# A two-layer gMLP and RG-LRU trunk: V weights kept for two stages, seven ring banks, a last block that stays on chip

**Trace summary.** How to read it: one execution, slowest core, us unless ns; L and a number is a source line. 1 busy time by engine, 2 the same in 40 slices (tenths; PEclk the granted TensorE clock), 3 DMA queues, 4 the chain that set the end, 5 groups by cost and what they waited for, 6 DMA issues and landing times.

```text
span 964.7 us, 15010 instructions; the slowest of 8 cores (958.0 to 964.7 us)
## 1 busy us (share of the span) xinstructions
PE 805.5 (83%) x4716; PEld 465.1 (48%) x4716; DVE 596.7 (62%) x879; ACT 504.2 (52%) x779; POOL 376.1 (39%) x324
## 2 busy tenths in 40 slices
PE   1889999488888799899878899799978987698592
PEld 1434477233333376565334477465334465455262
DVE  1346652256777863546788773545798773568764
ACT  4223421345767844345757854435656753567831
POOL 2014441114456543013565652113456653024471
PEclk9999999799999999999999999999999999799796
DMA  9998999999965789886878679786879558300015
GB/s 185 223 156 123 158 175 204 162 213 157 160 97 77 130 153 166 178 117 86 133 155 152 97 147 177 162 127 92 141 134 173 81 95 159 105 1 2 0 67 196
DMA packets 108333, 128.18 MB, mean 133 GB/s; under 512 B 2656, under 2 KB 101856, under 8 KB 108256
## 3 DMA queue, kind: packets, MB, share of 16 engines
q0 software_dynamic: 82976, 83.63, 61.2%
q1 hardware_dynamic: 25280, 43.60, 14.7%
HBM read 194.06 MB, written 16.78 MB: 219 GB/s over the span
## 4 chain that ended last, share of the span: by engine, by line
PE 41%; DVE 25%; issue 11%; DMA 11%; ACT 8%; POOL 3%; DVEq 1%; ACTq 0%; SPq 0%; POOLq 0%
PE ps L685 10%; PE ps L663 9%; DMA stg<-a_pk 8%; DVE XC L1091 7%; PE ps L726 5%; DVE THI L1122 5%; PE ps L704 5%; PE ps L652 5%; DVE GU L1063 4%; PE ps L696 3%; DVE TH L1059 3%; PE ps L642 2%; DMA x<-xa 2%; ACT TH L869 1%; DVE TG L1107 1%
## 5 line engine op out<-in xcount | busy, mean ns | idle before, releaser
L663 PE MATMUL ps<-hTA,stg 128*128 128x512 bf16 x1024 | 242.7, 390 | 25.0 <-DVE TH L1070 15.7
L663 PEld LDWEIGHTS ps<-hTA,stg 128*128 128x128 bf16 x1024 | 99.6, 100 | 149.1 <-issue 46.7
L652 PE MATMUL ps<-stg,hTA 128*128 128x512 bf16 x512 | 123.4, 394 | 25.1 <-DMA stg<-a_pk 24.5
L1091 DVE SCALAR_TENSOR_TENSOR XC<-ps,par_sb,XC 128x511 f32<-128x511 f32 x144 | 107.5, 747 | 38.1 <-ACT halo L891 27.5
L589 POOL TENSOR_TENSOR vn<-TH,GU 128x512 bf16<-128x512 f32 x64 | 89.3, 1396 | 75.8 <-DVE TH L1070 73.2
L685 PE MATMUL ps<-stg,vn 128*128 128x256 bf16 x1024 | 114.4, 273 | 0.9 <-POOL vn L589 0.9
L519 POOL DMA_DIRECT2D stg<-a_pk x64 | 59.2, 925 | 141.9 <-PE ps L652 96.7
L685 PEld LDWEIGHTS ps<-stg,vn 128*128 128x128 bf16 x1024 | 100.1, 98 | 14.9 <-issue 1.1
L1021 DVE BATCH_NORM_STATS2 stats<-vn 128x6 f32<-128x512 bf16 x64 | 43.7, 691 | 96.1 <-ACT vn L858 96.0
L858 ACT ACTIVATE vn<-ps 128x512 bf16<-128x512 f32 x64 | 37.6, 592 | 115.6 <-PE ps L652 115.5
L696 PE MATMUL ps<-hTB,winB 128*128 128x512 bf16 x384 | 90.9, 380 | 4.7 <-DVE hTB L957 4.7
(11 more groups left out here) (98 smaller groups left out, 1136.4 us busy)
## 6 DMA issues: line engine op xcount, KB each, us to landing
stg<-a_pk POOLq DMA_DIRECT2D x64, 1024.0 KB, 13.1
xa<-x SPq DMA_DIRECT2D x48, 512.0 KB, 7.9
stg<-b_out POOLq DMA_DIRECT2D x12, 768.0 KB, 9.9
x<-xa SPq DMA_DIRECT2D x16, 512.0 KB, 8.4
out<-xa SPq DMA_DIRECT2D x16, 512.0 KB, 3.1
winB<-b_in POOLq DMA_DIRECT2D x4, 1536.0 KB, 38.5
ws_raw<-a_w_s SPq DMA_DIRECT2D x1, 512.0 KB, 22.6
bs_b<-a_b_s SPq DMA_DIRECT2D x1, 512.0 KB, 25.1
```

What stands on the lines that cost most here:

```text
L652: ins = e.matmul(b[:, :], lhsT=hTA[:, dk, j * 128:(j + 1) * 128], rhs=wt[:, dk, :], start=(dk == 0), stop=(dk == 7))
L663: ins = e.matmul(b[:, :], lhsT=wt[:, h, dk, n0:n0 + 128], rhs=hTA[:, dk, :], start=(dk == 0), stop=(dk == 7))
L1091: ins = e.scalar_tensor_tensor(out=XC[m % 2][:, sh:512], in0=ps[m % 2][:, 0:512 - sh], scalar=par[:, P_CW + t * 12 + c:P_CW + t * 12 + c + 1],
```

**Starting point.**

- time, median of 3: 968.35 us
- profiled execution's own time: 966.31 us
- its span, slowest core: 964.7 us (cores 958.0 to 964.7)
- busy TensorE / VectorE / ScalarE / GpSimd: 805.5 / 596.7 / 504.2 / 376.1 us
- mean granted TensorE clock: 0.948 to 0.953 of full speed
- DMA moved: 128.18 MB, mean 133 GB/s

**Computes.**

```python
def rms_norm(x, w): return x * rsqrt(mean(x*x) + 1e-6) * w
# layer A (w_in 1024 x 6144, w_out 2048 x 1024)
u, v, g = split(rms_norm(x, w0) @ w_in, 3)
v = layer_norm(gelu(v)).reshape(S // 128, 128, 8, 256)
s = einsum('gts,nsgc->ntgc', tril(w_s), v) + b_s
x = x + (gelu(u) * s * silu(g)) @ w_out
# layer B (w_in 1024 x 3072, 12 heads of 128, w_out 1536 x 1024)
xb, g = split(rms_norm(x, w1) @ w_in, 2)
xc = causal_conv4(xb)
r, i = sigmoid(xc @ ga + ba), sigmoid(xc @ gx + bx)      # per head
log_a = -8 * r * softplus(-lam); a = exp(log_a)
h = scan(h_t = a_t * h_(t-1) + sqrt(1 - a*a) * i * xc)
x = x + (h * silu(g)) @ w_out
out = rms_norm(x, wf)
```

**Patch.**

- V's four weight chunks are loaded once for stages 0 and 1, into buffers over winB1 to winB3 and yTB (`vw`); winB1 to 3 are loaded once V of stage 1 is through with them. For stages 2 and 3 V streams as before.
- On the load queue, x of block 1, the residual quarter and `nfw` wait until V of stage 0 is done; in stage 1 the x loads of block 2 and the quarters wait for V too.
- Before the last stage the ring has seven banks (ps1 to ps7) and the convolution only ps0; in stage 4 it is as before.
- B's tiles move to other slots, spaced by two under V and by three under U/G (in stage 3 tighter at the end); scan and product come one slot earlier.
- a squared is a second Exp on ScalarE (`k2`), not a GpSimd product, up to tile 35; six AT buffers in stage 4.
- Block 3's x1 stays in `xa`: its scaled copy goes to `xs3`, it is not spilled, and the residual is added to it in place. Block 2's residual is read into `rt`. Block 3's norm goes in two halves, the first before the stage boundary.
- Block 3's output products for channel blocks 0 to 5 come inside stage 4 as eight units (`P`), added on their own; 6 to 11 stay at the end.

```diff
-XLOADS = [("A", 0), ("A", 1), ("A", 2), ("R", 0), ("A", 3), ("R", 1), ("R", 2), ("R", 3)]
+XLOADS = [("A", 0), ("A", 1), ("A", 2), ("R", 0), ("A", 3), ("R", 1), ("R", 2)]
-X_K = (7, 10, 13, 16, 18, 20, 22, 24, 26, 28, 30, 32)
+X_K = (7, 9, 11, 13, 15, 18, 21, 24, 27, 30, 33, 35)
+X_K_LAST = (7, 9, 11, 13, 15, 17, 19, 22, 25, 27, 29, 31)
+TAIL = 4 * SLOTS + 2
-        return 4 * SLOTS + 7 + m - ALONE
+        return TAIL + m - ALONE
-SCAN_AT = tile_slots(4, 5)
-Y_AT = tile_slots(5, 6)
+SCAN_AT = tile_slots(4, 4)
+Y_AT = tile_slots(5, 5)
+    return SLOTS * (tb + 2) + (OB_K[i] if tb < 2 else i // 2)
+HALF = 6
+PART_AT = by_slot((TAIL + (10, 11, 12, 12, 13, 13, 14, 14)[i], i) for i in range(8))
+NSQ_AT = norm_slots((25, 26, 27, 28), (0, 0, 1, 1), (-4, -3, 0, 0))
+NSC_AT = norm_slots((30, 30, 31, 31), (3, 3, 4, 4), (-2, -2, 0, 0))
+NT_AT = norm_slots((32, 32, 33, 33), (5, 5, 6, 6), (0, 0, 1, 1))
...
-WIN_AT = {33: 0, 41: 1, 47: 2, 55: 3}
+WIN_AT = {33: 0, 43: 1, 47: 2, 51: 3}
...
+    vw = [Region(at).take("vw%d" % i, [128, 8, 512], BF16)
+          for i, at in enumerate([win_at + 12288 * k for k in (1, 2, 3)] + [yTB_at])]
+    rt = [Region(hTA_at).take("rt0", [128, 2, D], F32), Region(biasT_at).take("rt1", [128, 2, D], F32)]
+    xs3 = Region(vn_at).take("xs3", [128, 4, D], F32)
...
-    bank_of = {u: ps[2 + i % 6] for i, u in enumerate(units)}
-    before_of = {u: units[i - 6] for i, u in enumerate(units) if i >= 6}
+        b = 1 + i % 7 if i < mixed else 2 + (i - mixed) % 6
+    def x_bank(m):
+        return ps[0] if m < ALONE else ps[m % 2]
...
+            else:
+                w.wait_ge(s_V, 16 * (s + 1))
             if s < 3:
                 for j in range(4):
...
                     load("A", s + 1, j)
+            if s < 2:
+                load_quarter(s, 0)
...
+            if s < 3:
                 for q in range(4):
                     spill(s, q)
...
         def load_winB(i):
+            if i >= 1:
+                w.wait_ge(s_V, 16 + 4 * i)
...
-        for n in range(3):
-            load_chunk(n)
+        for i in range(2):
+            load_vw(i)
...
-        load_chunk(3)
+        for i in range(2, 4):
+            load_vw(i)
+        for n in range(4):
+            load_chunk(n)
...
-            if m >= 2:
-                w.wait_ge(s_cv, m - 1)
+            if m >= 1:
+                w.wait_ge(s_cv, m if m <= ALONE else m - 1)
...
+            if m < ALONE:
+                if m >= 2:
+                    w.wait_ge(s_b, m - 1)
+                e.activation(out=aq_buf(m)[:, :], in_=at_buf(m)[:, :], func=AF.Exp,
+                             scale=k2[:, c:c + 1], bias=k2[:, c:c + 1]).then_inc(s_a2, 1)
...
-        for part in ((0, 9), (9, 10), (10, 11), (11, 12)):
+        for part in ((HALF, 9), (9, 10), (10, 11), (11, 12)):
```

More of the change, by code:

```diff
@@ L81 @@
 GB_AT = tile_slots(3, 4)
-SQ_AT = by_slot((x_slot(m + 2 - m % 3) + 1 if m >= ALONE else x_slot(m | 1) + 4, m) for m in range(NB))
-SCAN_AT = tile_slots(4, 5)
-Y_AT = tile_slots(5, 6)
+SQ_AT = by_slot((x_slot(m + 2 - m % 3) + 1 if m >= ALONE else x_slot(m | 1) + 3, m) for m in range(NB))
+SCAN_AT = tile_slots(4, 4)
+Y_AT = tile_slots(5, 5)
 G_END = x_slot(NB - 1) + 6
 OB_K = (9, 9, 11, 11, 13, 13, 15, 15)
-OB_AT = by_slot((SLOTS * (tb + 2) + OB_K[i], (tb, i)) for tb in range(3) for i in range(8))
@@ L90 @@
[L90 to L100, removed]
+def ob_slot(tb, i):
+    return SLOTS * (tb + 2) + (OB_K[i] if tb < 2 else i // 2)
@@ new lines, with norm_slots @@
+OB_AT = by_slot((ob_slot(tb, i), (tb, i)) for tb in range(3) for i in range(8))
+HALF = 6
+PART_AT = by_slot((TAIL + (10, 11, 12, 12, 13, 13, 14, 14)[i], i) for i in range(8))
+FSQ_AT = by_slot((ob_slot(tb, 7) + 1 + j // 2, (tb, j)) for tb in range(3) for j in range(4))
+FMS_AT = {ob_slot(tb, 7) + 2: tb for tb in range(3)}
+FSC_AT = by_slot((ob_slot(tb, 7) + 4 + j, (tb, j)) for tb in range(3) for j in range(4))
+def norm_slots(a, b, b_last):
+    return by_slot([(SLOTS * (tb + 1) + b[j], ("B", tb, j)) for tb in range(3) for j in range(4)]
+                   + [(SLOTS * 4 + b_last[j], ("B", 3, j)) for j in range(4)]
+                   + [(SLOTS * (tb - 1) + a[j], ("A", tb, j)) for tb in range(1, 4) for j in range(4)])
@@ L103 @@
+NSQ_AT = norm_slots((25, 26, 27, 28), (0, 0, 1, 1), (-4, -3, 0, 0))
+NSC_AT = norm_slots((30, 30, 31, 31), (3, 3, 4, 4), (-2, -2, 0, 0))
+NT_AT = norm_slots((32, 32, 33, 33), (5, 5, 6, 6), (0, 0, 1, 1))
+NMS_AT = dict([(SLOTS * (tb + 1) + 1, ("B", tb, 0, 4)) for tb in range(3)]
+              + [(SLOTS * (tb - 1) + 28, ("A", tb, 0, 4)) for tb in range(1, 4)]
+              + [(SLOTS * 4 - 3, ("B", 3, 0, 2)), (SLOTS * 4, ("B", 3, 2, 2))])
 class Waits:
@@ L171, in psum_units @@
             out += [("T", 2 + g, h) for h in range(2)]
+        if s == 4:
+            for tb, i in OB_AT.get(g, ()):
+                out.append(("oB", 8 * tb + i))
         for kind, tb, j in NT_AT.get(g, ()):
@@ L177, in psum_units @@
             out.append(("GB", m))
-        for tb, i in OB_AT.get(g, ()):
-            out.append(("oB", 8 * tb + i))
+        if s < 4:
+            for tb, i in OB_AT.get(g, ()):
+                out.append(("oB", 8 * tb + i))
+        for i in PART_AT.get(g, ()):
+            out.append(("P", i))
         if s < 4 and k >= 32:
             out.append(("O", 8 * s + k - 32))
+        if g == 4 * SLOTS - 1:
+            mixed = len(out)
     out += [("oB", 24 + i) for i in range(6)]
-    return out
+    return out, mixed
 def build_program():
@@ L228, in build_program @@
     xa = R.take("xa", [128, 5, D], F32)
+    hTA_at = R.at
     hTA = R.take("hTA", [128, 8, TB], BF16)
     hTB = R.take("hTB", [128, 8, TB], BF16)
+    vn_at = R.at
     vn = R.take("vn", [128, 4, AW], BF16)
@@ L233, in build_program @@
     yTB = R.take("yTB", [128, NCB, TB], BF16)
+    biasT_at = R.at
     biasT = R.take("biasT", [128, NCA, 128], F32)
@@ L254, in build_program @@
     k1 = R.take("k1", [128, NCB], F32)
+    k2 = R.take("k2", [128, NCB], F32)
     ba = R.take("ba", [128, NCB], F32)
@@ L271, in build_program @@
     bs_b = U.take("bs_b", [128, 8, 128], F32)
-    U = Region(bt_at)
+    U = Region(xc_at)
     ones_m = U.take("ones_m", [128, 128], F32)
+    vw = [Region(at).take("vw%d" % i, [128, 8, 512], BF16)
+          for i, at in enumerate([win_at + 12288 * k for k in (1, 2, 3)] + [yTB_at])]
+    rt = [Region(hTA_at).take("rt0", [128, 2, D], F32), Region(biasT_at).take("rt1", [128, 2, D], F32)]
+    xs3 = Region(vn_at).take("xs3", [128, 4, D], F32)
+    U = Region(vn_at + 3 * 4096)
+    AT2 = [U.take("AT2_%d" % i, [128, 512], F32) for i in range(2)]
     ps = [nc.alloc_psum_tensor("ps%d" % i, [128, 512], F32) for i in range(8)]
@@ L284, in build_program @@
     d_nfw = sem("d_nfw")
+    d_r2 = [sem("d_r2_%d" % i) for i in range(4)]
+    d_vw = [sem("d_vw%d" % i) for i in range(4)]
     d_stg = [sem("d_stg%d" % i) for i in range(4)]
@@ L358, in build_program @@
     s_rB = sem("s_rB")
-    units = psum_units()
-    bank_of = {u: ps[2 + i % 6] for i, u in enumerate(units)}
-    before_of = {u: units[i - 6] for i, u in enumerate(units) if i >= 6}
+    s_P = sem("s_P")
+    s_rP = sem("s_rP")
+    units, mixed = psum_units()
+    bank_of, before_of, last_in = {}, {}, {}
+    for i, u in enumerate(units):
+        b = 1 + i % 7 if i < mixed else 2 + (i - mixed) % 6
+        bank_of[u] = ps[b]
+        if b in last_in:
+            before_of[u] = last_in[b]
+        last_in[b] = u
+        if i == mixed - 1:
+            last_in_1 = last_in[1]
     def taken_out(u):
@@ L390, in rows, with scaled, result, result_part @@
         return xa[:, 1 + j, :].rearrange("p (q n) -> p q n", q=4)
-    def columns(kind, j, dk):
+    def scaled(kind, tb, j):
+        if (kind, tb) == ("B", 3):
+            return xs3[:, j, :].rearrange("p (q n) -> p q n", q=4)
+        return rows(kind, j)
+    def result(tb, j):
+        if tb == 2:
+            return rt[j // 2][:, j % 2, :].rearrange("p (q n) -> p q n", q=4)
+        return rows("B" if tb == 3 else "A", j)
+    def result_part(tb, q, jp):
+        if tb == 3:
+            return xa[:, q, jp * 512:(jp + 1) * 512].rearrange("p (j n) -> p j n", j=2)
+        if tb == 2:
+            return rt[jp][:, :, q * 256:(q + 1) * 256]
+        return xa[:, 1 + 2 * jp:3 + 2 * jp, q * 256:(q + 1) * 256]
+    def columns(kind, tb, j, dk):
+        if (kind, tb) == ("B", 3):
+            return xs3[:, j, dk * 128:(dk + 1) * 128]
         if kind == "B":
@@ L395, in columns, with out_part @@
         return xa[:, 1 + j, dk * 128:(dk + 1) * 128]
+    def x_bank(m):
+        return ps[0] if m < ALONE else ps[m % 2]
+    def out_part(s, i):
+        return (i // 2, i % 2) if s < 3 else (i % 4, i // 4)
     def thi_buf(m):
@@ L403, in thi_had, with at_buf, at_had @@
         return m - 4 if m < ALONE + 4 else None if m == ALONE + 4 else m - 5
+    def at_buf(m):
+        return AT[m % 4] if m < ALONE else (AT + AT2)[(m - ALONE) % 6]
+    def at_had(m):
```

(123 more changed lines are left out.)

66 lines of the change are left out of this document (34 added, 32 removed).

**Effect.** The edit cost 1.2% of the run time.

The changed kernel takes 980.66 us (median of 4 runs, 978.72 to 981.33) against 968.35 us; the ratio of the two is 1.0124, 95% interval 1.0103 to 1.0144. It is slower by about 12 us, where 927 us was forecast. One execution of the kernel before (1028.22 us) and, further down, one of the run with slots and square put back (1012.34 us) were in the chip's slower state and are left out of the times. The profiled execution's span is 979.6 us on its slowest core, 964.7 us on its fastest (before: 958.0 to 964.7).

The account below looks back on a forecast made before the run. TensorE was taken to bound the kernel, busy 805.5 of 964.7 us, leaving 159 us idle to win. Gains of 18, 10, 11 and about 9 sum to 48, less 7: about 927 us, 905 to 949 in 8 of 10.

Parts of the forecast that it names:

- Keeping V's weights, 18 us: V products' 24.5 us wait for packed weights: keeping four chunks for two stages and holding x back wins 18 us.
- Last block on chip, 10 us: Transposes' 30.3 us wait for scaled x: no spill wait, two row groups scaled early; 10 us of 20 idle won.
- the end in two halves, 11 us: From 925 to 965 us: residual read-back goes, six of twelve channel blocks move into earlier idle time; 11 us won.
- Seventh bank and wider spacing, 9 us: U and G products' 15.7 us wait on VectorE's bank releases: seventh bank and wider B tile spacing win about 9 us.
- Giving back 7 us: Before the last stage: one convolution bank makes X wait, and ScalarE takes 36 squares as second Exp; 7 us lost.
- The forecast's way to no gain: Single convolution bank costs each of 36 tiles over 1 us on TensorE: 36 us more, about 960 us.

**Why the prediction was wrong.**

The main cause of the slowdown is two scheduling parts of the change: the new slots of layer B's tiles, and the pair's decay on ScalarE as one piece (a second Exp instead of GpSimd's square, with Sqrt in the same slot). With both put back the kernel takes 945.0 us on average (941.5 to 951.9), 1.6 to 3.0% under the kernel before; with the change whole it takes 980.7. The two together cost about 35 us, and either one alone costs as much: with only the slots put back the kernel took 980.5 us, with only the square put back 979.0. Which part of the second counts, the extra Exp or the Sqrt moved next to it, no run separates.

How they do it is read from the traces. With the new slots a tile's convolution stands in slot 15, a pair's decay in slot 16 and the gates and G products in slot 17 (before, decays stood in slots 13 and 19), on the first U/G slots of a stage, where the layer norm's chain and the final norm's squares already stand in the in-order queues of VectorE and ScalarE. TensorE then waits in turn for the normalised V (3.0 us), a bank that a residual add releases (3.5), the gates' input behind the final squares (2.5) and the evacuation of U behind 8.2 us of decay (4.3): 13.3 us idle in stage 2, and the mean granted clock of that stretch was 0.67. The three slots around it took 34.6 us instead of 19.2. With the old slots that place is clean (19.4 us), but the 8.2 us piece then stands between the evacuations of slots that hold a tile every second slot, and U waits up to 4.0 us at each of three pairs. With the new slots and the square on GpSimd, the place still took 28.8 us, and what stages 2 and 3 won was lost in stage 1 and at the end. Moving one pair's decay by a slot shortened the place to 28.8 us and lengthened the rest of the stage by more (984.3 us).

**The bound and the steps that failed.** The forecast bounded the gain by TensorE's 159 us of idle time and treated the waits in it as removable one by one. They were removed nearly as listed, and the idle time stayed at 162.2 us, because engines that are not the bottleneck on average became the releasers: ScalarE was busy 53% of the span. The step that failed is that the new orders on ScalarE and VectorE were priced as a gain of 9 us (slots and seventh bank) and a loss of 7 (convolution bank and second Exp), where slots and decay together cost about 35. The largest wait of all, 33.7 us of the gates for ScalarE, had no term in the sum; it grew to 55.0 us, and is 35.1 with both parts put back.

**Keeping V's weights, 18 us: about right.** V's wait for weights, all of it before 210 us as the forecast had it, fell from 24.5 to 5.4 us. With slots and square put back, stage 0 ends 4.8 us sooner (157.1 against 161.9) and stage 1 is 12.0 us shorter, 16.8 in all, though no run has the kept weights alone. In the whole change stage 1 gained only 5.5 us, with a new wait of 4.9 us for layer B's input weights in it.

**Last block on chip, 10 us, and the end in two halves, 11 us: too high.** The stretch from stage 3's first output product to the end took 183.7 us before and after the change, and 178.0 with slots and square put back. Of the 30.3 us that the transposes waited before the change, 16.9 fell at the start and only 8.3 in the last block, so that 10 was more than there was to win. The read-back of the residual left the chain that ends last, as said. But the tiles of the last block set the pace there, not TensorE: from 805 us on the gates' product waits 25.9 us for ScalarE, before 20.4. The output products of block 2, which filled such gaps, now stand ahead of the first tile: it starts at 853, 21 us after the last A product at 832, where before it was 16 us (829 after 813).

**Seventh bank and wider spacing, 9 us: wrong.** U and G did lose their wait on VectorE, but the new slots put a decay and a tile at the start of the U/G slots. The bank itself, with the decay and slots of before, gives nothing that shows: 945.0 us on average with seven banks, 947.3 with six, where single runs scatter from 941.5 to 951.9.

**Giving back 7 us** for the one convolution bank and the second Exp is the term that sank the sum. The one convolution bank, with the seventh ring bank that it pays for, costs nothing measurable, and undoing the two in the changed kernel made it slower (985.3 us). The second Exp was costed as work on an engine with time to spare, and not by the length of the piece that it makes with its neighbours in program order. The forecast's way to no gain, the one bank at over 1 us for each of 36 tiles, came near the size of the loss by coincidence: the mechanism is another.

With both parts put back the time is 945 us and not 927: the other terms come to 23 us instead of 39, and most of what is missing is the end.

What stays open: on cores 0, 1, 3 and 7 stage 2 is 6 to 9 us longer than on the other four. There TensorE waits 4.4 to 6.7 us at one place for the gates' input (0.5 to 2.8 on the others), behind a square on ScalarE that waits for rows of x: 7.8 us on the slowest core, whose chain has the load at 505.37 us (`DMA xa<-x`, 12.37 us). It goes on all cores when slots and square are both put back; no run took it apart, and it is part of why the cores spread over 14.9 us instead of 6.7.

**What to carry to other kernels.**

Cost a move of work between engines by the longest piece in which the receiving engine, in its program order, serves nobody else, and compare it with what the bottleneck can do meanwhile on the banks it has; the mean busy share says nothing about it. When a change bundles several reorderings, two of them can each hide the other: undoing one at a time showed no gain here, undoing both gave 35 us. Cut the trace at the program's own stage marks first; it says which part of a bundle lost and which won.

**What was not expected of the hardware.**

TensorE's busy time rose by 11.9 us for the same 4716 products. With four waits of 2.5 to 4.3 us close together in stage 2's second U/G slot, the mean granted clock was 0.67 between 437.8 and 463.4 us, and eight products of 128x512 took 3.62 us at a granted clock of 0.50, the level of 1.2 GHz, where they take 1.89 at 2.4. So of a span longer by 14.9 us only 3.0 was more idle time. The eight cores together say the same: busy time rose by 10.3 us on average (1.3%) and idle time by 1.1, while the mean granted clock fell from 0.9505 to 0.939 (1.2%). The Trainium skill, "TensorE: Matmul & The Clock Gate", section "What's actually happening", says that the gate follows how busy the array has recently been; the fall after the waits agrees.

A switch of ScalarE's function table took 1.28 us, and three of them are 3.8 of the 8.2 us piece. The change needs fewer of them (62 against 73 on the slowest cores), and is slower all the same. The Trainium skill, "ScalarE: Activation LUTs", section "What ACT_TABLE_LOAD costs", gives 1283 ns for the load, as here, and 2.66 us for the whole switch with a drain; here the next activation started 0.02 us after the load (456.66 to 456.68), so the measurement decides for 1.28.
